# Splitting the compression product in three, and laying memory values out by rows, in a fused decoder layer

### Which function is being tuned?

```python
def compress_tokens(kv, phi_pos, phi_w1, phi_w2):   # block i: rows 16*i to 16*i+31
    ...
    for m in range(n_sub):                          # the two halves of a block
        part = jnp.einsum('bnscgd,csdh->bncgh', sub + pos[:, m]..., w1[:, m])
        part = part[:, m:m + n_cmp]
        ...                                         # hid: the sum over m, then SiLU, then phi_w2

mem_kv = (rmsnorm(mem, mem_norm_g) @ w_mem_kv).reshape(b, mem.shape[1], 2, MEM_HEADS, HEAD_DIM)
o_mem = cross_attend(q_mem, mem_kv[:, :, 0], mem_kv[:, :, 1])
```

### What does the change do?

- Compression: `cmp_t` is split into `c_hi` (ScalarE) and `c_lo` (VectorE), in two pieces for the keys and two for the values; the four `phi` tiles are split like the other weights; 16 float32 matmuls a tile become 48 split ones. Each half of a block has its own bank, and VectorE adds them with the shift.
- Memory values: the four weight tiles are laid out so that `m` is the stationary operand and 512 value columns stream, and rows come out on partitions. The turns go. ScalarE scales the rows on eviction; their inverse root is computed beside the old one, by two small matmuls and five operations on two columns. GpSimd later copies the rows into `v_rows`.
- First loads: `gains` goes to ScalarE's queue, and each group of `x_t` but the first is loaded in halves by two queues.
- A Sqrt on a constant is added on ScalarE ahead of the output projection.

```diff
-                if n >= 2:
-                    sp.dma_start(x_t[:, k1 - 1:k1, :], A["x_t"][:, k1 - 1:k1, :]).then_inc(x_in[n], 16)
+                if n:
+                    sp.dma_start(x_t[:, (k0 + k1) // 2:k1, :], A["x_t"][:, (k0 + k1) // 2:k1, :]).then_inc(x_in[n], 16)
...
+            act.dma_start(gains[:], A["gains"]).then_inc(gains_in, 16)
             for n, (k0, k1) in enumerate(HEAD):
-                last = k1 if n < 2 else k1 - 1
+                last = (k0 + k1) // 2 if n else k1
                 act.dma_start(x_t[:, k0:last, :], A["x_t"][:, k0:last, :]).then_inc(x_in[n], 16)
...
+            nc.scalar.activation(st[:, 14:15], ones[:, 0:1], ACT.Sqrt)
             for k in range(KB // 2 - 1):
                 for u in range(2):
                     split_hi(u, k + (J_OUT + 1))
...
             root_input(N_MEM, P1[:, 0:N_MEM], rms_v)
+            nc.vector.tensor_scalar(st[:, 8:10], P1[:, N_MEM:N_MEM + 2], 1.0 / D_MODEL, EPS, ALU.mult, ALU.add).then_inc(im_v, 1)
             inverse_root(N_MEM, inv_m, rms_r, 2)
+            v, y, t = st[:, 8:10], st[:, 10:12], st[:, 12:14]
+            dve.wait_ge(im_v, 1)
+            dve.wait_ge(im_r, 1)
+            ch.link(nc.vector.reciprocal(y, y))
+            ch.link(nc.vector.scalar_tensor_tensor(t, y, -0.5, y, ALU.mult, ALU.mult))
+            ch.link(nc.vector.tensor_tensor(t, t, v, ALU.mult))
+            nc.vector.scalar_tensor_tensor(y, t, 1.5, y, ALU.add, ALU.mult).then_inc(im_rdy, 1)
...
-                for u in range(2):
-                    part(u, k + (J_MEM + 2), m_hi, m_lo, N_MEM, ALL)
-                for u in range(2):
-                    pe.wait_ge(w_free[u], k + (J_MEM + 4))
-                    turn_value(u, k * 2 + u, 2)
+            for t in range(4):
+                u, j = t % 2, J_MEM + 2 + t // 2
+                pe.wait_ge(lo_ready[u], j + 2)
+                for i in range(4):
+                    kb = 4 * t + i
+                    high, low = (w[:, u, 4 * i:4 * i + 4, :].rearrange("p k c -> p (k c)") for w in (w_hi, w_lo))
+                    for n in range(2):
+                        out, rows = (S2, OB)[n], slice(n * P, (n + 1) * P)
+                        nc.tensor.matmul(out[:], m_hi[:, kb, rows], high, start=(kb == 0), stop=False)
+                        nc.tensor.matmul(out[:], m_lo[:, kb, rows], high, start=False, stop=False)
+                        mm = nc.tensor.matmul(out[:], m_hi[:, kb, rows], low, start=False, stop=(kb == KB - 1))
+                mm.then_inc(mm_done[u], 1)
...
-                pe.wait_ge(raw_ready[1], (J_PHI + k) * 16 + 16)
+                pe.wait_ge(lo_ready[1], J_PHI + k + 2)
                 for s in range(CMP_STRIDE):
-                    mm = nc.tensor.matmul(out, raw[:, 1, s, :], blocks[:, c, s], start=(m + s == 0),
-                                          stop=(m == 1 and s == CMP_STRIDE - 1), skip_group_check=True)
+                    if m == 0 and s % 8 == 0:
+                        pe.wait_ge(c_lo_rdy, 2 * c + s // 8 + 1 if c else 2)
+                    for n, (a, b) in enumerate(((w_hi, high[:, s]), (w_hi, low[:, c, s]), (w_lo, high[:, s]))):
+                        mm = nc.tensor.matmul(out, a[:, 1, s, :], b, start=(s + n == 0), stop=(s == CMP_STRIDE - 1 and n == 2), skip_group_check=True)
+                    if k == 1 and s == 7:
+                        mm.then_inc(c_half, 1)
                 mm.then_inc(mm_done[1], 1)
...
+            def cmp_low(c, q0, q1, count, half=None):
+                src, high, dst = cmp_t[:, c, q0:q1, :], c_hi[:, q0:q1, :], c_lo[:, c, q0:q1, :]
...
+                dve.wait_ge(c_hi_rdy, count)
+                nc.vector.tensor_tensor(dst, src, high.bitcast(f32), ALU.subtract).then_inc(c_lo_rdy, 1)
...
             for k in range(4):
                 query_tile(0, J_PHI + k, q_t[:, 12 + k, :])
+                if k == 1:
+                    cmp_low(1, 0, 2 * SEQS + 1, 3, 0)
                 dve.wait_ge(mm_done[1], J_PHI + k + 2)
-                dve.sem_inc(hi_ready[1], 1)
-                dve.sem_inc(lo_ready[1], 1)
                 dve.sem_inc(w_free[1], 1)
                 if k % 2 == 1:
                     hidden_in(k // 2)
+                if k < 3:
+                    split_lo(1, J_PHI + k + 1)
+                if k == 1:
+                    cmp_low(1, 0, 2 * SEQS + 1, 4, 1)
+                if k % 2 == 1:
                     hidden_out(k // 2)
```

More of the change, by code:

```diff
@@ L35 @@
 NGP = 32
+FIRST_SEQS = 5
 OUT_PARTS = ((0, 1), (1, 2), (2, 4), (4, 8), (8, 12), (12, 14), (14, 16))
@@ L123, in build @@
         kc = fixed("kc", [P, SEQS * GROUPS, N_CMP])
+        q_smp_at = top[0]
         q_smp = fixed("q_smp", [P, DEC_BATCH, HEADS, DEC_SEQ])
@@ L142, in build @@
         v_rows = at("v_rows", [P, 2, 12 * P], f32, V_)
+        c_hi = at("c_hi", [P, 2 * SEQS + 1, SEQ], f32r, V_)
+        c_lo = at("c_lo", [P, 2, 2 * SEQS + 1, SEQ], f32r, Z_)
+        mem_rows = at("mem_rows", [P, 2, 4 * P], f32, q_smp_at)
         rt = at("rt", [P, 2, TOK], f32, V_)
@@ L229, in build @@
         (gains_in, ones_rdy, wg0_rdy, hi1_rdy, lo1_rdy, x_squared, m_squared, x_summed, m_summed, ss_done, rms_v, rms_r, hi_x, lo_x, hi_m, lo_m, gn_in, gn_rdy, gn_done, gn_copied,
-         consts_in, g_turned, g_tanh, g_rows, pages_in, cmp_in, pos_in, own_cmp, hid_x, hid_e, hid_rdy, kc_done,
-         kc_rdy, v_turned, v_rows_rdy, kv_out, gate_wr, gate_rd, vnew_wr, win_wr) = [sem(n) for n in (
+         consts_in, g_turned, g_tanh, g_rows, pages_in, cmp_in, cmp_in2, c_hi_rdy, c_lo_rdy, c_half, mem_back, pos_in, own_cmp, hid_x, hid_e, hid_rdy, kc_done,
+         kc_rdy, im_v, im_r, im_rdy, v_turned, v_rows_rdy, kv_out, gate_wr, gate_rd, vnew_wr, win_wr) = [sem(n) for n in (
              "gains_in ones_rdy wg0_rdy hi1_rdy lo1_rdy x_squared m_squared x_summed m_summed ss_done rms_v rms_r hi_x lo_x hi_m lo_m gn_in gn_rdy gn_done gn_copied "
-             "consts_in g_turned g_tanh g_rows pages_in cmp_in pos_in own_cmp hid_x hid_e hid_rdy kc_done "
-             "kc_rdy v_turned v_rows_rdy kv_out gate_wr gate_rd vnew_wr win_wr").split()]
+             "consts_in g_turned g_tanh g_rows pages_in cmp_in cmp_in2 c_hi_rdy c_lo_rdy c_half mem_back pos_in own_cmp hid_x hid_e hid_rdy kc_done "
+             "kc_rdy im_v im_r im_rdy v_turned v_rows_rdy kv_out gate_wr gate_rd vnew_wr win_wr").split()]
         (s_ready, vc_rdy, max_rdy, exp_done, p_ready, pt_ready, pt_copied, o_ready, o_copied, z_rdy, z_tanh, z_done, g0_rdy,
@@ L286, in compression_page @@
                     sp.dma_start(cmp_t[:, c, 2 * b:2 * b + 2, n * PAGE:(n + 1) * PAGE],
-                                 A["cmp_pages"][bass.ds(page, 1), c, :, :, :].rearrange("a p g r -> p (a g) r")).then_inc(cmp_in, 16)
+                                 A["cmp_pages"][bass.ds(page, 1), c, :, :, :].rearrange("a p g r -> p (a g) r")).then_inc(cmp_in if b < FIRST_SEQS else cmp_in2, 16)
             for u in range(2):
                 sp.sem_inc(raw_ready[u], 16)
-            sp.dma_start(gains[:], A["gains"]).then_inc(gains_in, 16)
             for n, (k0, k1) in enumerate(HEAD):
                 sp.dma_start(raw[:, 0, k0:k1, :].rearrange("p k c -> p (k c)"), A["stream"][0, :, k0 * P:k1 * P]).then_inc(raw0_in[n], 16)
-                if n >= 2:
-                    sp.dma_start(x_t[:, k1 - 1:k1, :], A["x_t"][:, k1 - 1:k1, :]).then_inc(x_in[n], 16)
+                if n:
+                    sp.dma_start(x_t[:, (k0 + k1) // 2:k1, :], A["x_t"][:, (k0 + k1) // 2:k1, :]).then_inc(x_in[n], 16)
             for n in range(4):
@@ L412, in _ @@
                 pool.wait_ge(w_free[u], J_V + 1)
+            pool.wait_ge(v_rows_rdy, 2 + 4)
+            nc.gpsimd.tensor_copy(v_rows[:, :, 8 * P:12 * P], mem_rows[:]).then_inc(mem_back, 1)
+            pool.wait_ge(mem_back, 1)
+            for u in range(2):
+                pool.wait_ge(v_out[u], 48)
             nc.gpsimd.tensor_copy(q_smp[:].rearrange("p b h t -> p h b t"), q_t[:, :, SEQ:TOK].rearrange("p h (b t) -> p h b t", t=DEC_SEQ)).then_inc(smp_saved, 1)
@@ L470, in _ @@
             act.sem_inc(v_rows_rdy, 2)
+            act.dma_start(gains[:], A["gains"]).then_inc(gains_in, 16)
             for n, (k0, k1) in enumerate(HEAD):
-                last = k1 if n < 2 else k1 - 1
+                last = (k0 + k1) // 2 if n else k1
                 act.dma_start(x_t[:, k0:last, :], A["x_t"][:, k0:last, :]).then_inc(x_in[n], 16)
-                if n < 2:
-                    act.sem_inc(x_in[n], 16)
+            act.sem_inc(x_in[0], 16)
             def high_part(hi, x, gain, k0, k1, done):
@@ L522, in _ @@
             nc.scalar.activation(inv_m[:], rt[:, 0, 0:N_MEM], ACT.Sqrt).then_inc(rms_r, 1)
+            act.wait_ge(im_v, 1)
+            nc.scalar.activation(st[:, 10:12], st[:, 8:10], ACT.Sqrt).then_inc(im_r, 1)
             act.wait_ge(g_turned, 1)
@@ L527, in turned_v @@
             def turned_v(u, n, idx, m, new):
-                act.wait_ge(v_turned, n + 1)
+                act.wait_ge(v_turned, n - 3)
```

(107 more changed lines are left out.)

### Where does the old version spend its time?

One profiled execution on the slowest core, in us unless ns is written; L12 is line 12 of the kernel. 1 busy time (PEld: TensorE's weight loads), 2 busy tenths in 40 slices (PEclk: granted clock), 3 DMA queues, 4 the chain that ended last, 5 costly groups with the idle time before them and its releaser, 6 DMA issues.

```text
span 1134.7 us, 19609 instructions
## 1 busy us (share of the span) xinstructions
PE 1117.0 (98%) x8126; PEld 1087.5 (96%) x8126; DVE 596.1 (53%) x880; ACT 404.4 (36%) x560; POOL 64.0 (6%) x112
## 2 busy tenths in 40 slices
PE   8999999999999999999999999999999999999995
PEld 6999999998999999999999999999999999999995
DVE  5974443322435767765555558454454454454444
ACT  5733222211334445443333334333333333333332
POOL 0014000000000000000000000000000000002221
PEclk9999999999999999999999999999999999999998
DMA  7546675533554333258888834444444444464432
GB/s 269 206 167 200 206 271 193 187 120 119 185 178 156 111 112 110 77 168 279 283 269 292 266 128 168 167 168 167 168 167 168 171 149 148 152 243 148 149 139 92
DMA packets 63178, 201.78 MB, mean 178 GB/s; under 512 B 6416, under 2 KB 35536, under 8 KB 44800
## 3 DMA queue, kind: packets, MB, share of 16 engines
q1 hardware_dynamic: 58256, 185.87, 47.9%
q0 software_dynamic: 2400, 10.89, 2.9%
q10 hardware_dynamic: 2448, 3.97, 1.0%
HBM read 193.48 MB, written 11.41 MB: 181 GB/s over the span
## 4 chain that ended last, share of the span: by engine, by line
PE 96%; DVE 2%; DMA 1%; ACT 1%; issue 0%; SPq 0%; ACTq 0%; DVEq 0%
PE bank L1118 28%; PE bank L1120 28%; PE bank L1119 28%; PE bank L1207 3%; DMA x_t<-in_x_t 1%; PE bank L1141 1%; PE bank L1326 1%; DVE y_out L1101 0%; PE bank L1263 0%; PE bank L1319 0%; PE bank L1341 0%; DVE w_lo L686 0%; PE bank L1308 0%; PE bank L1241 0%; PE bank L1312 0%; PE bank L1348 0%
## 5 line engine op out<-in xcount | busy, mean ns | idle before, releaser
L1118 PE MATMUL bank<-h_hi,w_hi 128*128 128x320 f32 x1552 | 485.9, 313 | 0.1
L1120 PE MATMUL bank<-h_hi,w_lo 128*128 128x320 f32 x1552 | 480.0, 309 | 0.0
L1119 PE MATMUL bank<-h_lo,w_hi 128*128 128x320 f32 x1552 | 479.8, 309 | 0.0
L468 ACT ACTIVATE w_hi<-raw 128x2048 fp32r<-128x2048 f32 x137 | 262.4, 1915 | 606.7 <-PE bank L1120 547.6
L686 DVE TENSOR_TENSOR w_lo<-raw,w_hi 128x2048 fp32r<-128x2048 f32 x137 | 318.4, 2324 | 169.7 <-ACT w_hi L468 169.7
L1118 PEld LDWEIGHTS bank<-h_hi,w_hi 128*128 128x128 f32 x1552 | 291.5, 188 | 5.0 <-issue 3.8
L1119 PEld LDWEIGHTS bank<-h_lo,w_hi 128*128 128x128 f32 x1552 | 291.6, 188 | 0.5
L1120 PEld LDWEIGHTS bank<-h_hi,w_lo 128*128 128x128 f32 x1552 | 291.4, 188 | 0.0
L1118 PE MATMUL bank<-mrg_hi,w_hi 128*128 128x320 f32 x256 | 78.9, 308 | 0.0
L1119 PE MATMUL bank<-oz_lo,w_hi 128*128 128x320 f32 x256 | 78.9, 308 | 0.0
L1120 PE MATMUL bank<-oz_hi,w_lo 128*128 128x320 f32 x256 | 78.9, 308 | 0.0
(11 more groups left out here) (305 smaller groups left out, 1078.9 us busy)
## 6 DMA issues: line engine op xcount, KB each, us to landing
raw<-in_stream SPq DMA_DIRECT2D x141, 1024.0 KB, 5.0
cmp_t<-in_cmp_pages SPq DMA_DIRECT2D x32, 128.0 KB, 4.2
kt_moba<-in_moba_k SPq DMA_DIRECT2D x16, 256.0 KB, 5.3
kt_mem<-in_mem_k SPq DMA_DIRECT2D x8, 512.0 KB, 6.5
vs_moba<-in_moba_v SPq DMA_DIRECT2D x16, 256.0 KB
vs_mem<-in_mem_v SPq DMA_DIRECT2D x8, 512.0 KB
out_win_old<-in_cache_win POOLq DMA_DIRECT2D x8, 512.0 KB, 3.7
raw<-in_stream SPq DMA_DIRECT2D x11, 256.0 KB, 8.6
```

The lines of the kernel that those rows point to most:

```text
L468: nc.scalar.activation(w_hi[:, u], raw[:, u], ACT.Copy).then_inc(hi_ready[u], 1)
L1118: nc.tensor.matmul(out[:, 0:n], w_hi[:, u, kb, :], hi[:, kb, :], start=(kb == first), stop=False)
L1119: nc.tensor.matmul(out[:, 0:n], w_hi[:, u, kb, :], lo[:, kb, :], start=False, stop=False)
L1120: mm = nc.tensor.matmul(out[:, 0:n], w_lo[:, u, kb, :], hi[:, kb, :], start=False, stop=(kb == last))
```

### How long did it take before?

| what | before |
| --- | --- |
| median of 3 runs (lowest, highest) | 1134.16 us (1133.97, 1136.18) |
| profiled execution: time, span | 1136.53 us, 1134.7 us |
| TensorE (PE) busy | 1117.0 us, 98% |
| VectorE (DVE) busy | 596.1 us, 53% |
| ScalarE (ACT) busy | 404.4 us, 36% |
| chain that ended last | PE 96%, DVE 2%, DMA 1%, ACT 1% |

### Faster or slower?

New time over old: 0.9961, so close to no change.

| what | before | after |
| --- | --- | --- |
| median of 7 runs (lowest, highest) | 1135.41 us (1133.97, 1137.19) | 1131.01 us (1130.39, 1132.94) |
| profiled execution: time, span | 1136.53 us, 1134.7 us | 1131.01 us, 1129.2 us |
| TensorE busy | 1117.0 us | 1113.1 us |
| VectorE busy | 596.1 us | 615.5 us |
| ScalarE busy | 404.4 us | 420.8 us |

The kernel became faster: the ratio of the runs is 0.9961, 95% interval 0.9952 to 0.9970, or 4.4 us by the medians. The forecast was 8.9 us, counted from the earlier median of 1134.16. The time of 1131.0 lies above the range given, 1122.5 to 1129.5.

A forecast was written before the change was run, and what follows sets the result against it. TensorE, busy 98% of the span, was taken to bound the kernel. The terms 6.0 + 2.7 + 0.7 + 0.3 - 0.8 gave 8.9 us saved, so 1125.3 us, between 1122.5 and 1129.5.

The forecast's parts named there:

- The compression product: Compression blocks: 48 split matmuls at 0.139 us cost 6.70 us in place of 8.19; four blocks give 6.0 us.
- The strongest way named to the other side: New low parts on VectorE, about 11.0 us, stand before weight splits TensorE waits for; if all shows, 1136.3 us; slower 0.05.
- The turns of the memory values: Memory values: both turns go, the first worth 1.54 us, the second estimated at 1.2, together 2.7 us.
- The inverse root for the memory rows: Four linked VectorE operations on two columns, before the weight split TensorE awaits at about 85 us: 0.8 us back.
- The even first loads: At the head, the x_t load of 8.96 us is shared more evenly by two queues: 0.7 us saved.
- The square-root table: At the tail, the earlier square-root table saves perhaps 0.3 us.

### Why the prediction missed: one price was read from another layout

The forecast was 8.9 us and the measured gain 4.4 us. Nearly all of the miss is one term.

The compression product, the main term, was to fall from 8.19 us a block to 6.70, because a split product of 320 columns costs 0.147 us and 304 columns were scaled to 0.139. That step failed: the price was carried to another read pattern. The block measured 7.91 us, 0.165 us a product, so four blocks gave 1.1 us instead of 6.0. The 320-column products stream one contiguous run; the compression products stream 38 runs of 8 columns, 32 bytes long. That this layout is the cause was shown by changing it, together with the view of the bank over the same addresses, and nothing else. With the high parts stored in one run, the block fell to 7.07 us and the kernel to 1127.46 us, 3.6 us below the change; with the low products reading one run too (the low correction left out) the block was 6.71 us and the kernel took 1126.62 us. What it is in the pattern that costs, the shortness of the runs, the distance between them or the extra loops of the pattern, stays open, as does a part of the bank's view: with high parts in runs of 16 all of these changed, and the block took 7.23 us. The prediction had the number right and applied it to a read pattern for which the kernel before had only plain float32 evidence. On that evidence the layout looked free: float32 products in the same runs of 8 cost 8.19 / 16 = 0.512 us for 304 columns, 1.68 ns a column, and contiguous ones of 320 columns cost 6.73 / 12 = 0.561 us, 1.75 ns a column. At some 1.7 ns a column, against 0.46 for contiguous split products, the runs do not show.

The Trainium skill, in "SBUF — State Buffer", section "Door 1: The DMA port swizzle", describes lines of 16 bytes, with full bandwidth as long as consecutive accesses hit the same line at least twice. A run of 8 float32 fills two such lines, so by this rule it would stream at full rate and the block, by an estimate from it, would be near 6.7 us. The float32 products agree with it (1.68 ns a column in the runs, 1.75 contiguous); the split ones do not: 0.165 us a product against 0.140. The measurement decides.

The strongest way named to the other side, the new low parts on VectorE standing in front of weight splits, did not occur. VectorE spent 10.8 us on them, between 205 and 267 us, and TensorE waited for a weight's low part once, for 0.4 us near 83 us. In the traces with the high parts in runs of 16 and with all operands in one run it waited for one more, 1.1 and 0.8 us near 130 us, behind the transfer of a weight tile; that too is ahead of the first new low part.

The turns of the memory values, two gaps in which TensorE multiplied by the identity and waited for VectorE around it, were to give 2.7 us. They measured 1.54 and 1.17 us in the kernel before (the second from 120.28 to 121.60 us, less one product of 0.15), and both are gone. From the weight split near 82 us to the first compression block the trace gained 3.2 us. The other 0.5 us is not the change: the kernel before ran its 256-column products at 0.1178 us ahead of the first turn and the changed kernel at 0.1134, at a granted clock of 1.00 in both. With the old first loads put back, the same products of the changed kernel took 0.1178 us, and the stretch gained 2.5 us. What sets the pace of an execution stays open. The inverse root for the memory rows was to cost 0.8 us and cost 0.7 (79.85 to 80.55 us).

The even first loads were to give 0.7 us. The first product, which waits for x_t, went on 0.7 us earlier (11.05 against 11.77 us), as forecast, but the traced lead after it is 1.94 us: in the traced execution of the kernel before, TensorE was granted 0.50 of its clock, 1.2 GHz, from 12 to 15 us after a wait of 1.9 us with no product running, and in the changed one 1.00, 2.4 GHz. With the old loads alone put back, one traced execution had nearly the same wait, 1.8 us, and the full clock, so this part varies by execution; there the weight split that TensorE waits for near 82 us started at 81.30 us, against 81.28 in the change. In three more traces with the even loads, of kernels with the raw rows laid out otherwise, it started at 80.75 to 80.91, so at full clock these are worth 0 to 0.55 us by the traces, less than forecast. By medians the old loads cost 1.5 us (1132.51 against 1131.01), with intervals that overlap, and most of that is unexplained. The Trainium skill, in "TensorE: Matmul & The Clock Gate", section "What's actually happening", gives the same two levels and says that the number of matmuls at the lower one varies between runs; 0.50 in one trace and 1.00 in the other agree with that.

The square-root table was to save 0.3 us at the tail. The root did come 0.27 us earlier after the last output block (5.96 us ahead instead of 5.69), but the last six small matmuls took 1.54 us at a granted clock of 0.50, where before they took 1.10 at 0.74; in the four other traces with the new tail they took 0.90 to 1.56. By the end of the traced span nothing of it was left.

With the layout that the price belonged to, and the low correction left out, the kernel gained 9.2 us (1135.79 to 1126.62) against the 8.9 forecast. The compression and the turns earned their part of that; that the total comes so near is partly luck, since the tail gave nothing, the even loads gave less than forecast at full clock, and clock and pace differ between executions by up to 1.6 and 0.8 us.

### What carries over to other kernels?

A per-column price of a matmul belongs to the data type and to the layout of the moving operand together. Before carrying it over, look for a row with both the same; if there is none, forecast a range. When an operand is rewritten anyway, as by a split, let the rewrite also put the streamed columns in one run: here the ScalarE pass cost the same 2.23 us either way, and the kernel gained 3.6 us more.

### What did the runs show of the hardware?

- Split products of 304 columns took 0.165 us with the moving operand in runs of 8 (7.91 / 48) and 0.140 us in one run (6.71 / 48). For the high parts in runs of 16, an estimate that counts the low products at 0.162 us ((7.07 - 32 x 0.140) / 16) gives (7.23 - 16 x 0.162) / 32 = 0.145 us. From 38 runs to 19 most of the extra is gone; the distance between runs doubled with it.
- Plain float32 products in the same runs of 8 showed no extra (1.68 ns a column against 1.75 for contiguous ones of 320 columns).
- Contiguous split products cost nearly in proportion to their columns: 0.147 us for 320, 0.140 for 304, 0.229 for 512, that is 0.45 to 0.46 ns a column.
- The same split products ran at two paces at a granted clock of 1.00, 4.4 ns apart at both widths: 0.1134 or 0.1178 us for 256 columns, 0.2289 or 0.2333 for 512. In the kernel before the pace changed at a turn; between executions of the same products it made 0.8 us.
